# Two steps instead of one for each level of a recurrence's triangular inverse

### What does this kernel compute?

```python
proj = h @ w_in
rw_out, new_shift, new_s = _rwkv7_group(p_rw, shift_prev, s0, ...)   # recurrence, 8 heads of 64
s = jnp.einsum('bqhcd,bkhcd->bhcqk', q, k) * DA_SCALE                # attention, 4 heads, two maps
att = pm[:, :, 0] - lam * pm[:, :, 1]                                # pm = softmax(s)
m = jnp.concatenate([rw_out, da_out], axis=-1) @ w_out
h = LayerNorm_1(ALPHA * h + m)
# PEER: 128 rows of each of two tables (16384 x 1024, f32) per token
u = jnp.take(u_tab, idx, axis=0)
act = gelu(einsum('thed,td->the', u, xb))                            # dot products
vv = jnp.take(v_tab, idx, axis=0)
out = einsum('the,thed->td', gate * act, vv)                         # second-table products
h = LayerNorm_2(ALPHA * h + out)
```

### What was edited?

A level gets two steps, "joined" and "level", each with half the weights of the old one, and the first of them ends once the join's product is issued (TensorE: with the two identity products behind it) and, on ScalarE, once zs is copied. Since `merged` counts steps, attention's steps, which were spread over 24 steps of the recurrence in a segment of four chunks, are now spread over 29.

```diff
     if kind == "levels":
-        return [("level", 1.2, 0.7)] * 5
+        return [("joined", 0.6, 0.35), ("level", 0.6, 0.35)] * 5
...
                             tl.next(S["z_full"])
                             act.activation(zs[:, 0:s.chunks, :], pm[:, 1, 0:s.width].rearrange("p (c n) -> p c n", n=CH),
                                            ACT.Copy).then_inc(S["z_read"], 1)
+                            yield "joined"
                             if l < 5:
                                 tl.next(S["xm_full"])
...
                                 keep_block(2, w, xm)
                             tl.next(S["xt_ready" if l > 1 else "bon_read"])
                             keep_block(0, w, xt)
+                            yield "joined"
                             tl.next(S["z_read"])
...
                         for l in range(1, 6):
+                            yield "joined"
                             yield "level"
```

### What does the profiler show before the change?

How to read it: one execution, slowest core, us unless ns; L and a number is a source line. 1 busy time by engine, 2 the same in 40 slices (tenths; PEclk the granted TensorE clock), 3 DMA queues, 4 the chain that set the end, 5 groups by cost and what they waited for, 6 DMA issues and landing times.

```text
span 4325.7 us, 49152 instructions
## 1 busy us (share of the span) xinstructions
PE 2954.9 (68%) x18591; PEld 1603.2 (37%) x18591; DVE 2500.2 (58%) x5849; ACT 661.6 (15%) x1879; POOL 2316.5 (54%) x2194
## 2 busy tenths in 40 slices
PE   7886366677856777768567676667556666586576
PEld 5666344444513344345024333344122332231011
DVE  3437977556875656568755556469644455583311
ACT  3331122221101122101012112101011111000000
POOL 0001255456465666664655555554566666667664
PEclk9878677778978888779878887778776666688798
DMA  3115688889788988898888887898899989999997
GB/s 117 67 65 202 220 287 280 302 308 357 289 329 340 346 316 311 328 383 319 337 328 320 320 321 285 311 362 297 320 378 344 356 330 363 379 386 370 370 365 294
DMA packets 372965, 1330.61 MB, mean 308 GB/s; under 512 B 40348, under 2 KB 75576, under 8 KB 361592
## 3 DMA queue, kind: packets, MB, share of 16 engines
q0 software_dynamic: 314576, 1145.45, 70.6%
q1 hardware_dynamic: 58152, 182.02, 11.3%
HBM read 1315.76 MB, written 11.29 MB: 307 GB/s over the span
## 4 chain that ended last, share of the span: by engine, by line
PE 25%; DVE 23%; POOL 15%; issue 13%; DMA 11%; another core or an unknown queue 10%; ACT 3%; DVEq 0%; ACTq 0%; SPq 0%; POOLq 0%; PEldq 0%
POOL ring_u L757 8%; POOL ring_v L757 7%; DVE ring_u L1461 6%; PE pacc L1114 6%; DMA ring_u<-in_peer_u,idx 6%; PE pm L1075 6%; PE pm L1089 6%; DMA ring_v<-in_peer_v,idx_t 4%; PE pm L1094 2%; DVE arena L1719 1%; DVE arena L1720 1%; PE pm L1306 1%; DVE arena L1722 1%; PE pm L1320 1%
## 5 line engine op out<-in xcount | busy, mean ns | idle before, releaser
L757 POOL DMA_INDIRECT ring_u<-in_peer_u,idx x1088 | 1178.6, 1083 | 1266.2 <-DVE dots L1461 547.1
L1461 DVE CUSTOM_DVE_ANT_0 ring_u<-ring_u,h 128x1024 f32<-128x1024 f32 x1088 | 1295.7, 1224 | 580.5 <-DMA ring_u<-in_peer_u,idx 487.7
L1114 PE MATMUL pacc<-ring_v,spread_w 128*32 128x512 f32 x4128 | 1089.7, 747 | 533.2 <-DMA ring_v<-in_peer_v,idx_t 395.8
L757 POOL DMA_INDIRECT ring_v<-in_peer_v,idx_t x1032 | 1077.9, 1044 | 692.1 <-PE pacc L1114 342.3
L1114 PEld LDWEIGHTS pacc<-ring_v,spread_w 128*32 128x32 f32 x4128 | 174.4, 121 | 1171.7 <-DMA ring_v<-in_peer_v,idx_t 785.3
L1075 PE MATMUL pm<-hT,wts 128*128 128x256 f32 (+2 forms) x2656 | 548.0, 366 | 31.3 <-issue 21.3
L1089 PE MATMUL pm<-arena 64*64 64x64 f32 (+1 forms) x6256 | 374.0, 260 | 236.0 <-issue 117.4
L1075 PEld LDWEIGHTS pm<-hT,wts 128*128 128x128 f32 x2656 | 468.4, 210 | 148.0 <-issue 86.0
L1089 PEld LDWEIGHTS pm<-arena 64*64 64x64 f32 x6256 | 298.3, 160 | 397.9 <-issue 225.8
L1075 PE MATMUL pm<-wts,hT 128*128 128x384 f32 (+1 forms) x576 | 203.1, 508 | 5.5 <-DMA wts<-in_sets 5.5
L1075 PE MATMUL pm<-wts,mixT 128*128 128x128 f32 (+1 forms) x1152 | 150.8, 285 | 17.3 <-DMA wts<-in_sets 5.8
(11 more groups left out here) (233 smaller groups left out, 2793.3 us busy)
## 6 DMA issues: line engine op xcount, KB each, us to landing
wts<-in_sets SPq DMA_DIRECT2D x82, 1536.0 KB
ring_u<-in_peer_u,idx POOLq DMA_INDIRECT x1088
ring_v<-in_peer_v,idx_t POOLq DMA_INDIRECT x1032
wts<-in_sets SPq DMA_DIRECT2D x11, 1024.0 KB
arena<-in_subkeys SPq DMA_DIRECT2D x5, 1024.0 KB
arena<-in_x_prompt SPq DMA_DIRECT2D x8, 512.0 KB
out<-arena SPq DMA_DIRECT2D x64, 64.0 KB
out<-h POOLq DMA_DIRECT2D x8, 512.0 KB
```

Source lines behind the costliest of these rows:

```text
L757: pool.indirect_dma_start(out=out, out_offset=None, in_=table, in_offset=bass.IndirectOffsetOnAxis(ap=index.bitcast(U32), axis=0)).then_in ...
L1114: x = pe.matmul(pacc[out, c, :], spread_w[:, blocks % 2, quad, place % EIGHTH, :], row[:, c * 512:(c + 1) * 512], start=(place == 0), stop ...
L1461: x = v.tensor_tensor_reduce(ring_u[:, row, :], ring_u[:, row, :], h1[:, g % 4, :], 1.0, 0.0, ALU.mult, ALU.add, dots[:, slot:slot + 1])
```

### How long did it take before?

| | before |
|---|---|
| time, median of 3 (lowest to highest) | 4361.94 us (4334.26 to 4375.09) |
| profiled execution: time / span | 4327.88 / 4325.7 us |
| TensorE busy | 2954.9 us (68%) |
| VectorE busy | 2500.2 us (58%) |
| GpSimd busy | 2316.5 us (54%) |
| ScalarE busy | 661.6 us (15%) |
| moved by DMA | 1330.61 MB, mean 308 GB/s |
| chain that ended last | PE 25%, DVE 23%, POOL 15%, issue 13%, DMA 11% |

### What was expected?

The prediction took gathers that keep the DMA queues 84 to 89% busy and TensorE's single program order to bound the middle segments together. With attention's move at zero, 4362 - 12 = 4350 us, range 4295 to 4400 us.

### Faster or slower?

The edit cost 0.66% of the run time.

The changed kernel took 4385.89 us (median, 4351.22 to 4415.89) against 4354.45 us of the kernel before beside it (4325.81 to 4379.87): a ratio of 1.0066, with a 95% interval of 1.0044 to 1.0089. Its profiled execution took 4387.24 us, with a span of 4385.3 us. That of the kernel before, at 4327.88 us, lies at the fast end of its runs, so about half of the 59 us between the two traces is the spread of single executions.

A forecast was written before the change was run, and what follows sets the result against it.

The forecast's parts named there:

- attention's move counted as zero: Among the levels: four instead of three of nine attention steps, cover gained and lost, counted as zero.
- 17 us off TensorE's order: In the levels: 1.5 waits for zs covered in each of 16 pairs, 24 x 0.7 = 17 us less on TensorE.
- 10 to 12 us of them in the time: In the middle segments: with the DMA queues that full, 10 to 12 of the 17 us reach the time.
- The size of a half-piece: Second-table products on TensorE: four products, 4 x 0.264 = 1.06 us, covering one 0.7 us wait for zs.
- The rival that was named: First tile's weighted sum: TensorE arrives before softmax, 5 us lost in 16 pairs, about 4430 us; slower by over 1%: 0.18.
- No work was removed: Whole kernel: the change removes no work; ten level steps of half the weight replace five.
- 24 forecast: Between a level's first products and its wait for the copy: 1.5 half-pieces in each of 16 pairs, 24.
- The queues' share in the two stretches: Middle segments: gathers of table rows keep the DMA queues 84 to 89% busy.
- the direction: Whole kernel: faster, 4350 us from 4362 us; chance 0.24 for faster by over 1%, 0.58 for within 1%.

The follow-up runs named there:

- joins in full: Changed kernel with attention's steps at their old places and all the levels' product weight on each level's first step: 4370.59 us against 4365.66 us, 1.0017.
- moved later: Kernel before with levels counted as no steps for attention, so none of its steps stands among the levels: 4372.66 us against 4323.25 us, 1.0129.

### Why was the prediction wrong?

**The main cause.** The change did two things: it let table products stand between a level's first product and its wait, and, since the host's list spreads attention's steps by counting the steps of the recurrence, it moved attention's steps earlier, more of them into the levels. The second made the kernel slower, by about 19 of 4366 us when done alone. With attention back at its old places and the joins kept, the kernel took 0.9988 of the time before (0.9967 to 1.0010); with attention moved and no joins, 1.0044 (1.0022 to 1.0066), against 1.0066 (1.0044 to 1.0089) for the whole change. With the move made about three times over it took 1.0095 (1.0059 to 1.0131). A lower clock isn't the cause: with attention moved alone the mean granted clock was 0.796 of full speed, as in the runs of the kernel before beside it.

**The step that failed: attention's move counted as zero.** The prediction saw that four instead of three of nine steps would fall among the levels, weighed cover gained against cover lost, and put down nothing for it. Measured alone it was worth about 0.0044 x 4366 = 19 us, more than any other term of the sum. The count was short as well: nine steps are those of segments 0 and 1; in segments 2 and 3, where the two maps of a head get steps of their own, the list has thirteen, and six instead of four fall among the levels.

**The term that was oversized: 17 us off TensorE's order, 10 to 12 us of them in the time.** The forecast took a wait for zs of 42.0 + 27.0 = 69 us, 0.7 us in each of 100 levels, and let one half-piece of 1.06 us cover one wait (a half-piece is the table products of four gathered rows with one half of their columns). The two numbers are the same time counted twice: one is the idle time before weight loads and the other that before matrix products, and each time that a product waited, its weight load waited with it. In a level of the kernel before (start, us, engine, line; in brackets the idle time before and what ended it):

```profile
2570.76 1.13 PE L1094 MATMUL pm<-arena,block_in 128*128 128x256 f32 x4
...
2572.60 0.38 ACT L929 ACTIVATE arena<-pm 128x256 f32<-128x256 f32 x1 [2.56 <-remote]
2573.04 1.01 PEld L1089 LDWEIGHTS pm<-arena 64*64 64x64 f32 x32 [1.55 <-ACT arena L929]
2573.04 1.15 PE L1089 MATMUL pm<-arena 64*64 64x64 f32 x32 [1.15 <-ACT arena L929]
```

So TensorE's matrix products idled 27.0 us for zs, in 12 levels of the 100, in one of them for 8.5 us. From the 12 waits we estimate that a half-piece of 1.06 us in every level could have covered 10 us of it. The size of a half-piece is right by luck: the forecast took four times 0.264 us (1089.7 us over 4128 instructions), but a half-piece is eight such instructions (x8 in the row of line 1115 below), and it takes 1.06 us where nothing slows it down.

What was gained was less still. The idle time of the products was 27.0 us before, 17.9 us with the joins alone, 18.3 us with all the products of the levels put at the joins, 32.9 us with attention moved alone and 30.0 us with the change; the move three times over, without any joins, had 20.4 us, so even these 9 us may be the spread of single traces. With the joins alone the time was 0.9988 of that before, and the interval (0.9967 to 1.0010) doesn't rule out the 10 to 12 us. With all the products at the joins it was 1.0017 (0.9992 to 1.0041), and that does. Which half-pieces stand at which join isn't chosen by where TensorE idles: in one level of the changed kernel

```profile
2501.57 1.13 PE L1095 MATMUL pm<-arena,block_in 128*128 128x256 f32 x4
2501.68 0.38 ACT L929 ACTIVATE arena<-pm 128x256 f32<-128x256 f32 x1 [0.32 <-PE pm L1090]
...
2502.63 1.06 PE L1115 MATMUL pacc<-ring_v,spread_w 128*32 128x512 f32 x8
...
2503.62 1.15 PE L1090 MATMUL pm<-arena 64*64 64x64 f32 x32
...
2504.65 0.38 ACT L934 ACTIVATE arena<-pm 128x256 f32<-128x256 f32 x1 [1.59 <-PE pm L1090]
```

the identity products (line 1095) last until 2502.70, and the copy zs (line 929) has ended at 2502.06. There is nothing left to cover here; the table products that follow (line 1115) only push back the products that need zs (line 1090) and the copies behind them.

**The rival that was named wasn't it either.** The prediction's way to a slower end had TensorE reach the weighted sum of the first tile before the softmax is ready, at 5 us a pair. TensorE's wait for that result was 18.3 us in all before and 5.2 us after (the first line is of the kernel before, the second of the changed one):

```profile
PE pm L1314 <- DVE arena L1625: 18.3, 17, 2.2
```

```profile
PE pm L1316 <- DVE arena L1628: 5.2, 8, 2.4
```

It was 10.1 us with attention moved alone, which has the loss too. It rose only in the kernels that go further, to 64.2 us with the move made three times over and to 56.6 us with attention kept out of the levels. The side was right, the place of the loss was not.

**How the move costs, as far as the traces show it.** From the first pair of segment 1 to the first of segment 4, TensorE's idle time was 814, 822 and 808 us in the three traces with attention at its old places (before; joins alone; joins in full), and 847, 853 and 840 us in the three with it moved earlier (moved alone; the change; moved three times over). It isn't a measure of the time in general: with attention kept out of the levels it was 822 us, and that kernel had the highest ratio. The work that left the chunks left holes there: in the twelve pairs of segments 1 to 3 TensorE's busy time in the chunks fell from 329 to 280 us with the change, and its idle time, 146 us before, was 156 us. The other traces agree: 335 and 333 us busy with 167 and 143 us idle at the old places, 292 and 275 us busy with 172 and 164 us idle moved. In the levels the busy time rose from 232 to 305 us with the change, and the idle time from 78 to 96 us.

VectorE and the first ring follow. VectorE waits in its own order for TensorE's scores and for the recurrence's mean, and the dot products behind such a wait don't start before it ends. The wait for the mean, before and with the change:

```profile
DVE arena L1579 <- PE pm L1253: 67.3, 13, 11.5
```

```profile
DVE arena L1582 <- PE pm L1255: 122.8, 16, 18.3
```

It was 76.1 and 74.0 us in the other two traces with attention at its old places, and 113.5 and 125.7 us in the other two with it moved earlier. GpSimd's wait for VectorE to free first-table rows separates the same traces: 547, 592 and 566 us with the old places, 635, 636 and 623 us moved earlier, and 615 us moved later. Laid against what VectorE did during these waits, the 547 us before are 285 us of dot products, 194 us of its other instructions and 32 us in which it idled for TensorE; the 636 us with the change are 312, 222 and 64 us. VectorE's idling for TensorE inside GpSimd's wait is 32, 40 and 44 us with the old places, 86, 64 and 63 us moved earlier and 58 us moved later. So about a third of what the wait grew by is VectorE standing before TensorE's results; the rest is the same dot products and other work, of which more falls into GpSimd's waits.

With dot products of 8 instead of 1,024 columns, 1142 us of VectorE's busy time went, GpSimd waited 547.6 us for VectorE, as before, and the time was 1.0035 of that before. During that wait VectorE was at dot products for 79 us, at other work for 224 us and idle for TensorE for 138 us, so the equal totals aren't the same wait. (The granted clock was 0.789 of full speed in these runs and 0.803 in those of the kernel before beside them, and the trace is of a slow one, 4371 us.) The Trainium skill, in "PSUM — Partial Sum Buffer", section "Engine vs sequencer instructions", says that the queues of ScalarE, VectorE and GpSimd are strict FIFO. The trace agrees: in those 138 us VectorE sat idle with the dot products that GpSimd waited for behind the wait in its order.

**It isn't that levels are a bad place for attention.** With all of it kept out of the levels the kernel took 1.0129 (1.0097 to 1.0161). Its levels took 64 us less and its chunks 120 us more, and VectorE waited 336.9 us for the scores, where it had waited 158.1. That the kernel before is better because its attention steps stand at even distances in the order of the recurrence is our reading of the four lists that were tried; no run tests it by itself.

**What stays open.** Whether the loss goes through TensorE's order alone or needs VectorE's waits with the dot products behind them wasn't settled. With the small dot products the threefold move cost 1.0041, where it had cost 1.0095 with the full ones. That would fit a share of each, but the intervals, 0.3% to either side or more, are too wide for it. Nor was it tried which of attention's steps carries the loss, or whether it is attention's own instructions at all: a step of attention brings the table work that the list puts behind it, and with the move 48 instead of 43 of the 544 half-pieces stand in the levels. The 0.2% between the move alone and the whole change lies inside the intervals.

**What was right.** No work was removed, about as many half-pieces as forecast stand between a level's first products and its wait (23 in the list, 24 forecast), and the change stayed within 1% of the time. The queues' share in the two stretches that were read is 85 to 89%, where the prediction has 84 to 89%; nothing hangs on that. The measured median is inside the range that was given, but the direction was wrong.

### What carries over to other kernels?

Where a schedule is spread by counting steps, adding a step moves everything that is counted against it: compare the old and the new order for what the edit didn't name, and price that first. A short wait is worth filling only if nothing fills it yet; look in the timeline at what stands between the issue and the wait, not at the sum of the waits. The idle times of weight loads and of matrix products before the same line can be one wait seen twice, as here: look whether they end together before adding them. When two kernels show the same wait, look at what the awaited engine did in it before calling it the same. Here moving one chain's steps against the other cost 0.4 to 1.3% either way, with no engine near full.

### What was not expected of the hardware?

Taking 1142 us of busy time from VectorE, 46% of what it had, made this kernel no faster (1.0035, 1.0005 to 1.0065). In the trace its dot products idled 821.8 us for gathered rows instead of 487.7 us, VectorE waited 454.0 us for the scores instead of 158.1 us, and GpSimd waited 595.3 us instead of 342.3 us for TensorE to free second-table rows. The queues moved 305 GB/s on average with it, 308 GB/s before. TensorE's granted clock was lower at the same time, 0.789 of full speed on average over the runs against 0.803. What the small dot products would give at an equal clock was not measured.
